# Delta layer's first logits and first block multiplied tile by tile in the experts' stage; front's order and the hand-over to its output projection changed

### What is the reference?

```python
def first_block(x, ...):
    ...
        x = x + merged @ w_out[l]
        x = x + peer_layer(rmsnorm(x, norm_ffn_g[l]), w_peer_q[l], peer_sub_keys[l], peer_u[l], peer_v[l])
    return x

def gated_deltanet_mixer(h, w_in, conv_w, a_log, dt_bias, norm_w, w_out):
    bsz, t, _ = h.shape
    proj = h @ w_in
    qkv, z, b_logit, a_logit = jnp.split(
        proj, [GDN_CONV_DIM, GDN_CONV_DIM + GDN_V, GDN_CONV_DIM + GDN_V + GDN_V_HEADS], axis=-1)
    qkv = jax.nn.silu(causal_depthwise_conv(qkv, conv_w))
    ...
    beta = jax.nn.sigmoid(b_logit.astype(jnp.float32))
    g = -jnp.exp(a_log.astype(jnp.float32)) * jax.nn.softplus(
        a_logit.astype(jnp.float32) + dt_bias.astype(jnp.float32))
    ...
    o = chunked_gated_delta_rule(to_bht(q), to_bht(k), to_bht(v), to_bht(g), to_bht(beta))
    o = jnp.swapaxes(o, 1, 2)
    gate = jax.nn.silu(z.reshape(bsz, t, GDN_V_HEADS, GDN_HEAD_V).astype(jnp.float32))
    o = rms_norm(o, norm_w) * gate
    return o.reshape(bsz, t, GDN_V).astype(h.dtype) @ w_out

def second_block(x, pre_norm_w, post_norm_w, ...):
    for i in range(DEPTH_2):
        h = rms_norm(x, pre_norm_w[i]).astype(x.dtype)
        ...  # y = gated_deltanet_mixer(h, ...) for i = 0
        x = x + rms_norm(y, post_norm_w[i]).astype(x.dtype)
    return x
```

### What was edited?

Three things are changed.

1. The end of the experts' stage. The last pair's output is computed for tile 2 first, then tiles 0 and 1; the transposes of the fourth tile go between its output groups; the norm, the adds and the splits of the four tiles are interleaved in another order. The first delta block's weights are split here (ScalarE, then GpSimd). For the token half that is ready first, TensorE computes the logits (24 matmuls of 256 columns) and the first half of block 0 (24 more) while the other tiles are still being normed; the last transposes come between the logits' steps. The weights of block 1 are loaded here as well.
2. `gdn_front` computes the rest of both: the logits of the other half, the rest of block 0. The four steps of block 2 that filled the wait for the logits' rows in turn 0 are gone, so block 2 is computed whole in turn 1. ScalarE's split of a coming block stands behind the first tap in each turn of the value heads, as in turns 0 to 7, where it stood ahead of it.
3. The end of `gdn_back` and `go`. GpSimd splits step 0's weights first and ScalarE takes the high part of step 1's; TensorE multiplies step 0, then does the last heads' transposes, then step 1. In `go`, the residual and the gains are loaded behind the weights of k step 3 instead of step 2.

```diff
@@ class GfFirst
+    def logits(self, pe, ps, hh, hl, toks, first, count):
+        for k in range(first, first + count):
+            last = mm3(pe, ps[:, 7, toks], (self.bah[:, k, :], self.bal[:, k, :]), (hh[:, k, toks], hl[:, k, toks]), k == 0, k == KD - 1)
+        return last
+
+    def steps(self, pe, ps, hh, hl, toks, first, count):
+        for s in range(first, first + count):
+            g, k = s // KD, s % KD
+            last = mm3(pe, ps[:, g, toks], (self.wh[:, k, g * P:(g + 1) * P], self.wl[:, k, g * P:(g + 1) * P]),
+                       (hh[:, k, toks], hl[:, k, toks]), k == 0, k == KD - 1)
+        return last
...
@@ def project
-                    if k == 2:
+                    if k == led + 1:
                         if res_dram is not None:
                             sp.dma_start(x[:], res_dram.rearrange("(n p) d -> p n d", p=P)).then_inc(res_in, 16)
...
@@ def peer
-        ORDER, BANKS = [ND] + list(range(ND)), [2, 4, 6, 0]
+        ORDER, BANKS, TURN = [ND, 2, 0, 1], [2, 0, 4, 6], [2, 0, 4, 2]
+        BACK = slice(T // 2, T)
...
+                sp.dma_start(nxt.raw1[:], nxt.w1_dram).then_inc(nxt.raw1_in, 16)
...
# scalar engine, in place of a loop over the tiles
+                square(0)
+                root(0)
+                square(1)
+                root(1)
+                square(2)
+                high(0)
+                root(2)
+                high(1)
+                square(3)
+                root(3)
+                act.wait_ge(nxt.raw_in, 16)
+                act.wait_ge(fin, 2 * ND)
+                act.activation(nxt.wh[:], nxt.raw[:], ACT.Copy).then_inc(nxt.w_hi, 1)
+                high(2)
+                high(3)
...
# gpsimd
+                pool.wait_ge(nxt.w_hi, 1)
+                pool.wait_ge(nxt.ba_lo, 1)
+                pool.tensor_tensor(nxt.wl[:], nxt.raw[:], nxt.wh[:].bitcast(F32), ALU.subtract).then_inc(nxt.w_lo, 1)
...
# vector engine, in place of a loop over the tiles
+                mean(0)
+                add(1)
+                norm(0)
+                mean(1)
+                add(2)
+                norm(1)
+                add(3)
+                mean(2)
+                low(0)
+                norm(2)
+                low(1)
+                mean(3)
+                norm(3)
+                low(2)
+                low(3)
...
# tensor engine
-                        for o in range(2 * ND):
+                        for turn_now, o in enumerate((4, 5, 0, 1, 2, 3) if end else range(2 * ND)):
...
+                            if end and turn_now == 4:
+                                turn(0)
...
+                turn(1)
+                turn(2)
+                pe.wait_ge(lo_ok, 2)
+                pe.wait_ge(added, NT)
+                pe.wait_ge(nxt.ba_hi, 1)
+                pe.wait_ge(nxt.ba_lo, 1)
+                nxt.logits(pe, ps, hh, hl, BACK, 0, 5)
+                turn(3)
+                nxt.logits(pe, ps, hh, hl, BACK, 5, KD - 5)
+                pe.wait_ge(nxt.w_hi, 1)
+                pe.wait_ge(nxt.w_lo, 1)
+                nxt.steps(pe, ps, hh, hl, BACK, 0, KD)
...
@@ def gdn_front
# scalar engine
-                    if KH <= it < NB - 2:
-                        high(it + 2)
                     first_tap(it)
...
-                    if it < KH:
+                    if it + 2 < NB:
                         high(it + 2)
...
# tensor engine
-                for k in range(KD):
-                    last = mm3(pe, ps[:, 7, :], (bah[:, k, :], bal[:, k, :]), (hh[:, k, :], hl[:, k, :]), k == 0, k == KD - 1)
-                last.then_inc(logits, 1)
-                all_of(project(0))
-                third = project(2)
+                front, back = slice(0, T // 2), slice(T // 2, T)
+                first_w.logits(pe, ps, hh, hl, front, 0, KD).then_inc(logits, 1)
+                first_w.steps(pe, ps, hh, hl, back, KD, KD)
+                first_w.steps(pe, ps, hh, hl, front, 0, 2 * KD).then_inc(proj, 1)
                 for it in range(NB):
-                    ahead = third if it == 1 else project(it + 1) if it + 1 < NB else iter(())
+                    ahead = project(it + 1) if it + 1 < NB else iter(())
...
-                            for _ in zip(range(4), third):
-                                pass
                             pe.wait_ge(r_in, 160)
                             pe.wait_ge(row_a, 6)
...
@@ def gdn_back
# tensor engine
-                lead_in_both(pe, ps, ot, nxt, GO_LEAD)
+                lead_in(pe, ps, ot, nxt, GO_LEAD)
                 pe.wait_ge(joined, 2 * KH - 4)
                 pe.wait_ge(merged, NM)
                 pe.wait_ge(z_sb, 2 * KH)
                 pe.wait_ge(og_ok, NM)
                 for h in range(KH - 2, KH):
                     for half in range(2):
                         turn(h, half, NM)
+                lead_in_next(pe, ps, ot, nxt, GO_LEAD)
```

More of the change, by code:

```diff
@@ L208, in __init__ @@
         self.raw = nc.alloc_sbuf_tensor_at("gf_raw0", [P, KD, 2 * P], F32, offset=TOP - GF_AT - 32 * 1024)
-        self.ba_dram, self.w_dram = ba_dram, w_dram
-        self.ba_in, self.ba_hi, self.ba_lo, self.raw_in = (nc.alloc_semaphore(f"gf_first_{n}") for n in ("ba_in", "ba_hi", "ba_lo", "raw_in"))
+        self.wh = nc.alloc_sbuf_tensor_at("gf_wh0", [P, KD, 2 * P], F32R, offset=TOP - GF_AT - 20 * 1024)
+        self.wl = nc.alloc_sbuf_tensor_at("gf_wl0", [P, KD, 2 * P], F32R, offset=TOP - GF_AT - 12 * 1024)
+        self.raw1 = nc.alloc_sbuf_tensor_at("gf_raw1", [P, KD, 2 * P], F32, offset=TOP - GF_AT - 40 * 1024)
+        self.ba_dram, self.w_dram, self.w1_dram = ba_dram, w_dram[0, 0], w_dram[1, 0]
+        self.ba_in, self.ba_hi, self.ba_lo, self.raw_in, self.raw1_in, self.w_hi, self.w_lo = (
+            nc.alloc_semaphore(f"gf_first_{n}") for n in ("ba_in", "ba_hi", "ba_lo", "raw_in", "raw1_in", "w_hi", "w_lo"))
+    def logits(self, pe, ps, hh, hl, toks, first, count):
[8 more added lines that the diff above has]
+        return last
 class GdnFirst:
@@ L1161, in lead_in, with lead_in_next @@
                 (first.wh[:, cols], first.wl[:, cols]), True, False)
-def lead_in_both(pe, ps, src, first, tiles):
+def lead_in_next(pe, ps, src, first, tiles):
     pe.wait_ge(first.w_hi, 2)
     pe.wait_ge(first.w_lo, 2)
[L1168 to L1173, removed]
+    for n in tiles:
+        rows = slice(n * P, (n + 1) * P)
+        for half in range(2):
+            cols = slice(half * D // 2, (half + 1) * D // 2)
+            mm3(pe, ps[:, 2 * n + half, :], (src[0][:, 1, rows], src[1][:, 1, rows]),
+                (first.wh1[:, cols], first.wl1[:, cols]), False, False)
 def begin_half(pe, ps, bank, hh, hl, first, at, steps):
@@ L1508, in by_k @@
         def by_k(m):
-            return ps[:, BANKS[m]:BANKS[m] + 2, :].rearrange("p a (b c) -> p (a b) c", c=P)
+            return ps[:, TURN[m]:TURN[m] + 2, :].rearrange("p a (b c) -> p (a b) c", c=P)
         def bank(n, p):
@@ L1729, in _, with square, root, high @@
                 act.activation(nxt.bah[:], nxt.ba[:], ACT.Copy).then_inc(nxt.ba_hi, 1)
[L1730 to L1740, removed]
+                def square(m):
+                    act.wait_ge(added, m + 1)
+                    act.activation(hl[:, :, rows(m)], x[:, ORDER[m], :].rearrange("p (k c) -> p k c", c=P), ACT.Square,
+                                   accum_out=ss[:, m:m + 1]).then_inc(squared, 1)
+                def root(m):
+                    act.wait_ge(mean_ok, m + 1)
+                    act.activation(rt[:, m:m + 1], ms[:, m:m + 1], ACT.Sqrt).then_inc(root_ok, 1)
+                def high(m):
+                    act.wait_ge(back, m + 1)
+                    act.activation(hh[:, :, rows(m)], by_k(m), ACT.Copy).then_inc(hi_ok, 1)
+                square(0)
[13 more added lines that the diff above has]
+                high(3)
             @block.gpsimd
@@ L1969, in _, with add @@
                 dve.wait_ge(gain_in, 16)
[L1970 to L1982, removed]
-                    if m >= 2:
-                        dve.wait_ge(hi_ok, m - 1)
-                        dve.tensor_tensor(hl[:, :, rows(m - 2)], by_k(m - 2), hh[:, :, rows(m - 2)].bitcast(F32), ALU.subtract).then_inc(lo_ok, 1)
+                def add(m):
+                    dve.wait_ge(fin, 2 * m)
+                    dve.tensor_tensor(x[:, ORDER[m], :], flat(ps[:, BANKS[m]:BANKS[m] + 2, :]), x[:, ORDER[m], :], ALU.add).then_inc(added, 1)
@@ new lines, in mean, with norm @@
+                def mean(m):
+                    dve.wait_ge(squared, m + 1)
+                    dve.tensor_scalar(ms[:, m:m + 1], ss[:, m:m + 1], 1.0 / D, EPS, ALU.mult, ALU.add).then_inc(mean_ok, 1)
+                def norm(m):
+                    dve.wait_ge(root_ok, m + 1)
+                    dve.reciprocal(rs[:, m:m + 1], rt[:, m:m + 1]).then_inc(rstd_ok, 1)
+                    dve.wait_ge(rstd_ok, m + 1)
+                    if m >= 2:
+                        dve.wait_ge(back, m - 1)
```

(53 more changed lines are left out.)

46 lines of the change are left out of this document (17 added, 29 removed).

### What did one profiled run look like?

How to read it: one execution, slowest core, us unless ns; L and a number is a source line. 1 busy time by engine, 2 the same in 40 slices (tenths; PEclk the granted TensorE clock), 3 DMA queues, 4 the chain that set the end, 5 groups by cost and what they waited for, 6 DMA issues and landing times. The chain is left out here.

```text
span 2890.2 us, 38524 instructions
## 1 busy us (share of the span) xinstructions
PE 2776.7 (96%) x14098; PEld 2397.4 (83%) x14098; DVE 1841.1 (64%) x3302; ACT 1223.0 (42%) x2184; POOL 745.1 (26%) x492
## 2 busy tenths in 40 slices
PE   7999999999999999998999999899899889999998
PEld 6789678799999999997888888777677768888887
DVE  5436733489979998667788887645925554444442
ACT  4434732332347776232333333467336643222222
POOL 0013300033324333554333232144433420000000
PEclk9999999999999999999999999999999999999999
DMA  3212122544358998999999999487284331222232
GB/s 132 88 44 78 52 73 95 183 148 134 117 190 297 337 357 326 374 373 366 352 362 356 360 362 343 147 265 247 62 234 138 109 139 59 97 100 102 87 113 69
DMA packets 275292, 568.13 MB, mean 197 GB/s; under 512 B 46064, under 2 KB 163696, under 8 KB 265680
## 3 DMA queue, kind: packets, MB, share of 16 engines
q1 hardware_dynamic: 234896, 422.11, 43.4%
q0 software_dynamic: 36864, 134.23, 12.0%
q10 hardware_dynamic: 3392, 9.96, 1.0%
HBM read 482.18 MB, written 84.02 MB: 196 GB/s over the span
## 5 line engine op out<-in xcount | busy, mean ns | idle before, releaser
L44 PE MATMUL gla_to_pe_ps<-hh,pe_uh 128*128 128x384 f32 x1024 | 349.6, 341 | 8.5 <-issue 7.6
L46 PE MATMUL gla_to_pe_ps<-hh,pe_ul 128*128 128x384 f32 x1024 | 344.3, 336 | 0.0
L45 PE MATMUL gla_to_pe_ps<-hl,pe_uh 128*128 128x384 f32 x1024 | 344.1, 336 | 0.0
L44 PE MATMUL gla_to_pe_ps<-pe_vh,pe_whi 128*128 128x512 f32 x768 | 299.8, 390 | 7.9 <-DVE pe_vl L1943 7.9
L45 PE MATMUL gla_to_pe_ps<-pe_vl,pe_whi 128*128 128x512 f32 x768 | 299.3, 390 | 0.0
L46 PE MATMUL gla_to_pe_ps<-pe_vh,pe_wlo 128*128 128x512 f32 x768 | 299.2, 390 | 0.0
L1768 POOL DMA_INDIRECT pe_gu<-in_u_rows,pe_urow x128 | 199.5, 1558 | 272.8 <-DVE pe_gu L1904 260.0
L1778 POOL DMA_INDIRECT pe_gv<-in_v_w,pe_vrow x128 | 163.0, 1273 | 327.9 <-DVE pe_acc L1913 308.0
L44 PEld LDWEIGHTS gla_to_pe_ps<-hh,pe_uh 128*128 128x128 f32 x1024 | 194.0, 189 | 10.3 <-issue 8.8
L1711 ACT ACTIVATE pe_whi<-pe_hw 128x768 fp32r<-128x768 f32 x64 | 54.2, 847 | 336.8 <-PE gla_to_pe_ps L46 276.7
L45 PEld LDWEIGHTS gla_to_pe_ps<-hl,pe_uh 128*128 128x128 f32 x1024 | 193.8, 189 | 0.3
(11 more groups left out here) (623 smaller groups left out, 6910.6 us busy)
## 6 DMA issues: line engine op xcount, KB each, us to landing
pe_first_u<-in_u_w SPq DMA_DIRECT2D x128, 512.0 KB, 6.0
pe_v_raw<-in_v_w SPq DMA_DIRECT2D x128, 512.0 KB, 8.3
hidden_scratch<-pe_hs SPq DMA_DIRECT2D x64, 384.0 KB, 7.5
gate_scratch<-pe_stage SPq DMA_DIRECT2D x48, 512.0 KB, 10.2
pe_hw<-hidden_scratch SPq DMA_DIRECT2D x64, 384.0 KB, 5.0
pe_gate<-gate_scratch SPq DMA_DIRECT2D x64, 384.0 KB, 5.8
gf_raw<-in_gdn_w SPq DMA_DIRECT2D x16, 1024.0 KB, 7.1
sc_first_raw<-in_sc_w SPq DMA_DIRECT2D x16, 1024.0 KB, 4.9
```

The costliest lines, as they stand in the source:

```text
L44: pe.matmul(out, lh, rh, start=start, stop=False)
L45: pe.matmul(out, lh, rl, start=False, stop=False)
L46: return pe.matmul(out, ll, rh, start=False, stop=stop)
```

### How long did it take before?

| what | value |
|---|---|
| time, median of 3 | 2887.88 us (2886.78 to 2892.02) |
| the profiled execution's own time | 2892.02 us |
| its span | 2890.2 us |
| TensorE busy | 2776.7 us (96%) |
| VectorE, ScalarE, GpSimd busy | 1841.1, 1223.0, 745.1 us |
| experts' last output matmul to the front's first matmul, by the timeline | 1833.9 to 1849.15 us |
| last operation of the experts' block, by the timeline | VectorE, 1846.23 us, 1.23 us long |
| front's logits on TensorE, by the timeline | 1849.15 to 1856.5 us |
| start of one 128x512 matmul to the next at the full granted clock | 0.23 us |
| start of one 128x256 matmul to the next at the full granted clock | 0.12 us |
| granted clock 1830:1840, 1840:1850, 1850:1860 | 0.94, 0.50, 0.88 |
| a tile's eight transposes at the full clock, at half of it | 1.0, 2.0 us |

### Faster or slower?

New time over old: 0.9926, so faster.

The whole change takes 2867.19 us (median of 4, 2865.76 to 2870.06) against 2888.02 us beside it: ratio 0.9926, 95% interval 0.9911 to 0.9942, so 20.8 us faster by the medians and 0.74% by the ratio. The profiled execution took 2870.06 us, its span 2868.3 us; TensorE was busy for 2772.1 us (97%). Measured once more beside other executions of the kernel before, it took 2868.01 us against 2888.63 us, ratio 0.9918 (0.9892 to 0.9945). The ratio of a comparison is not the quotient of its two medians; where the two differ, the text goes by the ratio and its interval.

The account below looks back on a forecast made before the run. TensorE was taken as the limit nearly everywhere, so its idle time counts. Terms 0.7 + 1.9 + 1.8 + 1.9 = 6.3 us less, rounded down a little, gave 2882.3 us, range 2875 to 2889.

Parts of the forecast that it names:

- 1.9 us for turn 9: Front's turn 9: VectorE's 3.89 us wait for a tap, no longer behind a 1.9 us split, gives 1.9 us less.
- 1.8 us foretold: Back's end: the 3.64 us wait for step weights shrinks, 12 matmuls go behind the transposes; about 1.8 us gets through.
- 1.9 us foretold: Next stage after the back: the 1.92 us wait goes, weights no longer being loaded behind the residual; 1.9 us less.
- 0.7 us foretold: Front's first half: net 0.7 us less, with the row chain gaining about 3.5 us and 2.8 us returning in turn 1.
- The term for the row chain: Front's first half: GpSimd's 4.63 us subtraction starts sooner, ending the 4.98 us VectorE operation's delay; gain about 3.5 us.
- the 2.8 us for the four steps of block 2: Front's turn 1: the steps that filled turn 0's wait return as 12 matmuls at 0.23 us, costing 2.8 us.

### Why was the prediction wrong?

The forecast was 2882.3 us, 5.7 us faster, with 2875 to 2889 us as its range; the kernel took 2867.19 us, 20.8 us faster. The direction was right and each of the three changes had its terms, but their sum was less than a third of the gain, and the largest part of the gain was in none of them.

**The main cause.** The largest part, 11.1 us of the 21.9 us between the two profiled spans, is that from turn 10 to turn 13 of the front (a turn computes one block of columns, turns 8 to 15 those of the value heads) VectorE hardly waits behind GpSimd any more. Each turn GpSimd subtracts the low part of a weight block, 4.6 us. Before, an elimination step of VectorE, 0.48 us long, began 0.04 us after it and took 4.93 us; so did one in each of the next three turns (4.92, 4.97, 4.95 us). After, the subtraction began beside VectorE's taps, its convolution steps that read PSUM, in each of these four turns; they took 4.02 us with or without it, and the elimination step behind them 1.04 to 1.69 us. From the taps of turn 9 to those of turn 15 it was 87.2 us before and 76.1 us after. The Trainium skill, SBUF — State Buffer, section "SBUF: two separate sides", says that VectorE, for an operation with two SBUF inputs, and GpSimd take a shared pair of ports as a lock for a whole instruction, and that whichever begins first holds it. By that rule the trace agrees: 0.04 us late cost 4.4 us, and the taps, with one input in PSUM, paid nothing.

**Why it repeats itself.** ScalarE writes the next weights' high part and the next tap only after VectorE's taps of the turn before. Once VectorE is 4.4 us late, ScalarE is late with it, GpSimd's subtraction comes late too, and lands on the next turn's elimination steps: successive taps stood 15.3 to 19.1 us apart (2028.34, 2044.04, 2059.34, 2078.39). Without the first meeting ScalarE waits for TensorE instead, which has the next block ready every 12.0 us, and VectorE has done its share by then: taps 11.6 to 13.0 us apart (2025.21, 2037.14, 2048.69, 2061.65). In the whole change's trace the last elimination step ahead of the taps of turn 10 had begun only 0.28 us before the subtraction: the whole stretch hangs on some tenths of a microsecond there. With the old kernel's elimination steps dealt out so that turn 9 is 1.0 us lighter by the durations of its steps, and nothing else changed, the time fell from 2888.63 to 2878.27 us (ratio 0.9964, 0.9952 to 0.9976). With the new kernel's turn 9 made 1.1 us heavier, a step took 4.82 us again and the time rose from 2868.01 to 2876.61 us. One run does not fit in time: with the old kernel's subtraction held back until VectorE's first tap, the stretch fell from 87.2 to 75.3 us in the trace, but the kernel was not shown to be faster (2879.8 against 2885.34 us, ratio 1.0001, 0.9982 to 1.0019). The old kernel beside it ran from 2871.23 to 2891.68 us, and whether its short executions lacked the collisions is open. So the 11.1 us are a reading of traces, and in time it is the two dealt-out kernels that bear it out. Nothing in the change aimed at this pattern; that the kernel fell into the better one was luck.

**The step that failed: 1.9 us for turn 9.** The prediction saw that ScalarE's split would move behind the first tap, and priced it as an earlier tap in one turn. The tap wait did shrink, from 3.89 to 2.80 us, and the taps came 1.1 us earlier behind those of turn 8 (14.9 instead of 16.0 us); with ScalarE's order alone in the old kernel it was the 1.9 us foretold. What it left out is what that operation triggers: GpSimd's subtraction and whom that meets. It had used this very meeting, in turn 0, for another term, and did not ask for it in turns 10 to 13, though the 4.9 us steps stood in the trace. In turn 9 itself the moved split did harm: the subtraction now came behind the taps, and VectorE's next small step took 3.71 us instead of 0.69 us. Nor is the new order by itself the reason for the gain: with it alone the old kernel's traced execution still had all four stretched steps (88.4 us for the stretch), and the changed experts' stage with the old order had none over 1.4 us from turn 10 to the taps of turn 13 (71.6 us, less than with the new order).

**What moved the arrival.** In the four traces with the changed experts' stage and start of the front, TensorE's eight transposes of turn 8 took 1.35 to 1.91 us; in the five without it 1.03 us. In the whole change the granted clock was 0.79 and then 0.50 of full speed (of the two levels 1.2 and 2.4 GHz, the lower) in the two stretches of 2 us around them. TensorE had been idle for 1.32 us shortly ahead, but so it had in the kernel before, which kept 1.00, so the idle time alone does not account for the fall. It made the block for turn 10 ready 12.9 us behind that of turn 9 instead of 12.0 us, which gives VectorE 0.9 us more, against the 0.28 us above. From the trace of the whole change, with the busy times of TensorE, its weight loads, VectorE, ScalarE and GpSimd, then the granted clock, DMA share and GB/s:

```profile
2004.00:2006.00 2.00, 1.50 (x6) 1.22 (x7) 0.96 (x5) 0.97 (x5) 0.00 (x0) 0.79 0.36 74
2006.00:2008.00 2.00, 2.00 (x9) 1.70 (x8) 0.20 (x1) 0.99 (x2) 0.00 (x0) 0.50 0.82 311
```

A slower matrix engine thus seems to have made the kernel faster. This is argued from the traces: no run held the clock and changed nothing else.

**The back: 1.8 us foretold.** The back took 233.4 us instead of 240.1 us. With this part alone changed it took 233.4 us too, but old backs in other kernels took as little as 235.3 us, so 2 to 7 us is what can be said. Of the 6.7 us, 3.9 us lie between VectorE's last step of the recurrence and the next stage (25.9 us before, 22.0 us after): the wait of 3.64 us for step 0's weights fell to 0.22 us, and the transposes of the last heads no longer stand behind 24 matmuls but behind 12. The prediction had the mechanism and let half of it through.

**The output projection's stage (`go`): 1.9 us foretold, 2.5 us measured, by another way.** The wait of 1.92 us for the weights of k step 3, which the prediction let go, did go. But a wait of 1.72 us for those of step 2, which the prediction did not foresee, came in its place: ScalarE got that block 5.1 us after the stage's start instead of 3.6 us, and TensorE was there earlier. So the waits gave 0.2 us. The rest is the clock: before, TensorE had been idle for 6.56 us ahead of the stage, the granted clock was 0.50 in its first 3.8 us (the lower of the two levels), and its first 24 matmuls took 7.8 us; after, it had been idle for 1.22 us, the clock was 1.00, and they took 5.6 us. With this part alone changed the idle time was 1.51 us, the clock 1.00 and the new wait 0.53 us, and the stage took 104.0 us instead of 107.7 us. All nine traces agree: the five with the old back were idle for 6.56 to 6.62 us and began `go` at 0.50, the four with the new one for 1.22 to 1.51 us and began it at 1.00.

**The first half of the front: 0.7 us foretold, about 2.5 us measured.** The moved work came out as said: the front's block began 3.6 us later, at 1852.5 instead of 1849.0 us, and the logits reached VectorE at 1855.76 instead of 1856.55 us. The taps of turn 8 came 2.5 us earlier (1992.88 instead of 1995.36 us), though the experts' last output was 2.0 us later, of which about 1 us is the transposes now ahead of it. The term for the row chain was too large: the operation of 4.98 us fell to 0.68 us, but the one ahead of it, 0.42 us before, now waited for the subtraction and took 3.17 us, so from the logits to `cols` it was 28.9 instead of 30.8 us, 1.9 us of the 3.5 us foretold. The term that failed is the 2.8 us for the four steps of block 2 that no longer fill turn 0. They cost nothing: TensorE had waited 1.7 us for ScalarE in turn 1, and ScalarE's first tap of turn 2, busy without a gap before it, began at 1899.73 instead of 1902.41 us, the whole lead of `cols` (1884.61 instead of 1887.32 us) kept.

In sum, by the traces: 11.1 (turns 9 to 15) + 6.7 (back) + 4.4 (from the experts' last output to the front's first taps) + 2.5 (`go`) + 1.2 (to the taps of turn 9, 1.1 of it that turn's earlier tap) - 2.0 (front's end) - 2.0 (a later last output of the experts' stage) = 21.9 us.

### What carries over to other kernels?

When an operation is moved, follow what it releases: list the operations of VectorE and GpSimd that will newly overlap, and look in the old trace for operations several times as long as their equals. Where a stretched operation delays the engine that triggers the next one, the loss repeats every turn, and a fraction of a microsecond at the entry can be worth over 10 us. Such a stretch is better made safe by design (less work ahead of the race, or the long operation tied to the one that it does not disturb) than left to timing, and its kernel should be compared over many executions. Tying the operation was tried here: it removed the stretched steps from the trace, but no gain in time was shown (ratio 1.0001).

### What did the runs show of the hardware?

- Whichever began first ran on, and the other waited for its end: an elimination step that began 0.04 us behind GpSimd's subtraction took 4.93 us instead of 0.48 us, one that began 3.05 us behind it (in the kernel where the subtraction waits for the taps) 2.11 us, and both ended 0.3 to 0.6 us after the subtraction did. A step already under way was not stretched (0.49 us, the subtraction beginning 0.28 us after it); the subtraction then took 4.72 us instead of 4.62 us, and up to 5.07 us beside longer steps.
- At the start of `go` the granted clock stood at 0.50 for 3.8 us in each of the five traces where TensorE had been idle for 6.56 to 6.62 us, and at 1.00 in the four where it had been idle for 1.22 to 1.51 us. In the front's turn 8 it fell to 0.50 in the whole change and stayed at 1.00 in the kernel before, behind the same idle time of 1.32 us.
- The old kernel's times spread widely: from 2871.23 to 2891.68 us in 31 executions on one chip, and from 2883.73 to 2898.0 us in 18 on another, while eight of the whole change lay between 2864.22 and 2871.45 us. What makes the spread is open, as only one execution of the old kernel was traced. Some of it lies elsewhere than in the collisions: in the five traces with the old experts' stage, on the same code, its last output began between 1828.0 and 1833.4 us.
